# Sums of squares of nine RMS norms on four column groups of TensorE, added up by two matmuls some slots later

### What does this kernel compute?

```python
def rmsnorm(x, g):
    xf = x.astype(jnp.float32)
    r = lax.rsqrt(jnp.mean(xf * xf, axis=-1, keepdims=True) + RMS_EPS)
    return (xf * r).astype(x.dtype) * g

def macaron_half_ffn(x, g, wg, wu, wd):
    h = rmsnorm(x, g)
    return x + 0.5 * ((jax.nn.silu(h @ wg) * (h @ wu)) @ wd)
...
# D_MODEL 1024, D_FF 2816, 2048 prompt and 4 x 16 sample tokens per core
y = macaron_half_ffn(y, *ffn1)
q, k, v, u = split_projection(rmsnorm(y, mix_norm), w_in)
attn = swa(q, k, v, ...)                 # sliding window of 128, sinks, bias
ssm = s5_block(u, x0, ...)               # complex-diagonal recurrence, GELU, GLU
y = y + jnp.concatenate([attn, ssm], axis=-1) @ w_out
y = macaron_half_ffn(y, *ffn2)
...
y_out = rmsnorm(y, final_norm)
```

### What was edited?

Three kinds of norm can now be split: those of the in-projections (all five tiles), the final norms of half 0, and those of the first two tiles (2 and 3) in the last down stage. The sums before both feed-forward networks and the last two final tiles stay as they were. In a split norm the step `mp` writes four partial sums: chunk kc goes through 32 columns of the ones matrix to output partitions 32 x (kc mod 4) and up, two chunks to each group. ScalarE copies the partial sums as bf16 to one half of the norm's buffer, and VectorE writes the rest that bf16 lost to the other half. After further slots the step `ms` adds the four groups by two full-width matmuls, one for each half, and Ln takes the factor 32 that this needs. The two split `yield None` and the in-projection's own put two more slots between the squares and Ln.

```diff
...
@@ -469,11 +469,18 @@
         for _ in self.norm_fin(gi, ti, bank):
             pass
 
-    def norm_fin(self, gi, ti, bank, o=0, n=None):
+    def norm_fin(self, gi, ti, bank, o=0, n=None, split=False):
+
+
         S = self.S
         n = TT[ti][1] if n is None else n
         rb = (ti + (o > 0)) % 2
-        self.add('ms', gi, ti, bank, o, n, rb, self.bank[bank], self.rt[rb])
+        if split:
+            self.add('mp', gi, ti, bank, o, n, rb, self.bank[bank], self.rt[rb])
+            self.bank[bank] = self.rt[rb] = [(S.ln, (gi, ti, o))]
+            yield None
+            yield None
+        self.add('ms', gi, ti, bank, o, n, rb, self.bank[bank], self.rt[rb], split)
         self.bank[bank] = [(S.ln, (gi, ti, o))]
         yield None
         for kc in range(KC):
@@ -492,12 +499,12 @@
     def final_gen(self, half):
         for i, ti in enumerate(HALF[half]):
             yield None
-            yield from self.final_tile(ti, 6 + i % 2)
-
-    def final_tile(self, ti, bank, o=0, n=None):
+            yield from self.final_tile(ti, 6 + i % 2, split=True)
+
+    def final_tile(self, ti, bank, o=0, n=None, split=False):
         n = TT[ti][1] if n is None else n
         kc = 0
-        for c in self.norm_fin(3, ti, bank, o, n):
+        for c in self.norm_fin(3, ti, bank, o, n, split):
             if c is not None:
                 kc += 1
                 if kc % 2 == 0:
@@ -600,7 +607,7 @@
                 self.square(*a)
             if fin is not None:
                 fin.drain()
-            fin = Stream(self.final_tile(ti, 4 + k % 2, o, n), 1.0)
+            fin = Stream(self.final_tile(ti, 4 + k % 2, o, n, k < 2), 1.0)
         fin.drain()
 
     def main(self):
@@ -749,14 +756,19 @@
             self.add('win', half, 'q%d' % i, fr[1])
         gs = []
         for i, ti in enumerate(tiles[:2]):
-            g = self.norm_fin(1, ti, 6 + i)
+            g = self.norm_fin(1, ti, 6 + i, split=True)
             next(g)
             gs.append(g)
+        yield None
+        yield None
+        for g in gs:
+            next(g)
+            next(g)
         yield None
         for _ in gs[0]:
             yield 2.0
         if len(tiles) > 2:
-            g = self.norm_fin(1, tiles[2], 6)
+            g = self.norm_fin(1, tiles[2], 6, split=True)
             next(g)
             gs.append(g)
         bk = [4, 5]
@@ -1116,8 +1128,27 @@
         for step in self.plan.steps:
             kind, a = step[0], step[1:]
 
-            if kind == 'ms':
+            if kind == 'mp':
                 gi, ti, bank, o, n, rb, had, _ = a
+                en.wait_ge(S.const, 'eps')
+                en.after(had)
+                for kc in range(KC):
+                    g = 32 * (kc % 4)
+                    en.wait_ge(*sqtok(S, gi, kc, ti, o))
+                    mm = e.matmul(ps[bank][g:g + 32, :n], m.ones[:, 0:32], m.hs(kc, ti)[:, o:o + n], start=kc < 4, stop=kc >= 4,
+                                  skip_group_check=True)
+                mm.then_inc(*S.mp((gi, ti, o)))
+
+            elif kind == 'ms' and a[-1]:
+                gi, ti, bank, o, n, rb, _, _, _ = a
+                hl = m.rt[rb].bitcast(BF16)
+                en.wait_ge(S.mhi, (gi, ti, o))
+                en.wait_ge(S.mlo, (gi, ti, o))
+                e.matmul(ps[bank][:, :n], m.ones[:], hl[:, 0:n], start=True, stop=False)
+                e.matmul(ps[bank][:, :n], m.ones[:], hl[:, 512:512 + n], start=False, stop=True).then_inc(*S.ms((gi, ti, o)))
+
+            elif kind == 'ms':
+                gi, ti, bank, o, n, rb, had, _, _ = a
                 en.wait_ge(S.const, 'eps')
                 en.after(had)
                 for kc in range(KC):
@@ -1394,12 +1425,19 @@
                 en.after(had)
                 e.activation(out=m.hs(kc, ti)[:, o:o + n], in_=m.xs(kc, ti, o, n), func=AF.Square).then_inc(*S.sqa((gi, kc, ti, o)))
 
+            elif kind == 'mp':
+                gi, ti, bank, o, n, rb, _, rt_had = a
+                en.wait_ge(S.mp, (gi, ti, o))
+                en.after(rt_had)
+                e.activation(out=m.rt[rb].bitcast(BF16)[:, 0:n], in_=ps[bank][:, :n], func=AF.Copy).then_inc(*S.mhi((gi, ti, o)))
+
             elif kind == 'ms':
-                gi, ti, bank, o, n, rb, _, rt_had = a
+                gi, ti, bank, o, n, rb, _, rt_had, split = a
                 rt = m.rt[rb]
                 en.wait_ge(S.ms, (gi, ti, o))
-                en.after(rt_had)
-                e.activation(out=rt[:, :n], in_=ps[bank][:, :n], func=AF.Ln, bias=m.epst[:, 0:1], scale=1.0).then_inc(*S.ln((gi, ti, o)))
+                if not split:
+                    en.after(rt_had)
+                e.activation(out=rt[:, :n], in_=ps[bank][:, :n], func=AF.Ln, bias=m.epst[:, 0:1], scale=32.0 if split else 1.0).then_inc(*S.ln((gi, ti, o)))
                 en.wait_ge(S.ln, (gi, ti, o))
                 e.activation(out=rt[:, :n], in_=rt[:, :n], func=AF.Exp, scale=-0.5).then_inc(*S.rstd((gi, ti, o)))
 
@@ -1579,6 +1617,12 @@
                 en.wait_ge(*xtok(S, NORM_ST[gi], kc, ti, o))
                 en.after(had)
                 e.tensor_tensor(out=m.hs(kc, ti)[:, o:o + n], in0=x, in1=x, op=mul).then_inc(*S.sqd((gi, kc, ti, o)))
+
+            elif kind == 'mp':
+                gi, ti, bank, o, n, rb, _, _ = a
+                hl = m.rt[rb].bitcast(BF16)
+                en.wait_ge(S.mhi, (gi, ti, o))
+                e.tensor_tensor(out=hl[:, 512:512 + n], in0=ps[bank][:, :n], in1=hl[:, 0:n], op=sub).then_inc(*S.mlo((gi, ti, o)))
 
             elif kind == 'row':
                 gi, ti, kc, o, n, rb = a
```

More of the change, by code:

```diff
@@ L56 @@
 class Signals:
-    ENGINE = ('const', 'sqa', 'sqd', 'ms', 'ln', 'rstd', 'row', 'gate', 'up', 'silu', 'prod', 'down', 'res',
+    ENGINE = ('const', 'sqa', 'sqd', 'mp', 'mhi', 'mlo', 'ms', 'ln', 'rstd', 'row', 'gate', 'up', 'silu', 'prod', 'down', 'res',
               'proj', 'uev', 'qev', 'kev', 'vproj', 'vev', 'kvo', 'score', 'pexp', 'pv', 'den', 'lnd', 'rden', 'attn',
@@ L67, in __init__ @@
         self.dmas = {}
-        (self.const, self.sqa, self.sqd, self.ms, self.ln, self.rstd, self.row, self.gate, self.up, self.silu, self.prod,
+        (self.const, self.sqa, self.sqd, self.mp, self.mhi, self.mlo, self.ms, self.ln, self.rstd, self.row, self.gate, self.up, self.silu, self.prod,
          self.down, self.res, self.proj, self.uev, self.qev, self.kev, self.vproj, self.vev, self.kvo, self.score,
```

### What does the profiler show before the change?

The page is one execution under the profiler, slowest core; times in us unless marked ns, Lnnn a source line. Parts: engine busy times, 40 slices in busy tenths (PEclk is TensorE's granted clock), DMA queues, the critical chain, the costliest instruction groups (busy, mean ns, idle before and its releaser), DMA issues.

```text
span 1262.9 us, 22095 instructions; the slowest of 8 cores (1254.2 to 1262.9 us)
## 1 busy us (share of the span) xinstructions
PE 1212.5 (96%) x7738; PEld 663.1 (53%) x7738; DVE 669.1 (53%) x1382; ACT 397.9 (32%) x720; POOL 126.9 (10%) x210
## 2 busy tenths in 40 slices
PE   4999999999999999999999999999999897999997
PEld 1444444445565566655556444444445564666666
DVE  3457755363487459743551686489424551222226
ACT  3434311542223522233352124522243431101123
POOL 1112110120000000011200000000111000110000
PEclk9999999999999999999999999999999998999999
DMA  8779765495453345344484643444445096563413
GB/s 185 153 121 238 143 112 96 73 113 93 88 110 64 55 76 105 70 72 69 63 112 71 125 95 64 75 94 95 68 76 90 12 206 126 86 114 67 74 29 143
DMA packets 74827, 123.81 MB, mean 98 GB/s; under 512 B 27800, under 2 KB 42552, under 8 KB 74304
## 3 DMA queue, kind: packets, MB, share of 16 engines
q0 software_dynamic: 43632, 80.79, 41.7%
q1 hardware_dynamic: 31088, 41.61, 11.5%
HBM read 186.60 MB, written 18.58 MB: 162 GB/s over the span
## 4 chain that ended last, share of the span: by engine, by line
PE 84%; DMA 5%; DVE 4%; ACT 3%; issue 3%; DVEq 0%; SPq 0%; ACTq 0%; POOLq 0%; POOL 0%
PE ps L1143 45%; PE ps L1155 22%; PE ps L1167 2%; DMA wf<-wgu 2%; PE psy L1356 2%; PE ps L1356 2%; PE psy L1167 2%; DVE hA_s L1589 1%; PE psy L1220 1%; PE ps L1192 1%; DMA xT_s<-xT 1%; DMA wf<-wd 1%; DVE hB_s L1589 1%; PE ps L1201 1%; PE psy L1251 1%
## 5 line engine op out<-in xcount | busy, mean ns | idle before, releaser
L1143 PE MATMUL ps<-hB_s,wf 128*128 128x384 bf16 (+1 forms) x2112 | 332.4, 318 | 9.7 <-DMA wf<-wgu 6.5
L1143 PE MATMUL ps<-hA_s,wf 128*128 128x512 bf16 x1376 | 304.5, 380 | 5.0 <-DVE hA_s L1589 2.9
L1155 PE MATMUL ps<-aT_s,wf 128*128 128x512 bf16 (+4 forms) x1628 | 302.9, 342 | 2.3 <-DMA wf<-wd 2.2
L1143 PEld LDWEIGHTS ps<-hB_s,wf 128*128 128x128 bf16 x2112 | 206.4, 98 | 131.2 <-issue 15.8
L1598 DVE TENSOR_TENSOR aT_s<-ps,sg_s 128x512 bf16<-128x512 f32 (+2 forms) x220 | 130.4, 595 | 269.6 <-PE ps L1143 233.8
L1411 ACT ACTIVATE sg_s<-ps 128x512 f32<-128x512 f32 (+2 forms) x220 | 114.1, 522 | 447.5 <-PE ps L1143 441.6
L1155 PEld LDWEIGHTS ps<-aT_s,wf 128*128 128x128 bf16 x1628 | 154.8, 98 | 136.4 <-issue 11.3
L1143 PEld LDWEIGHTS ps<-hA_s,wf 128*128 128x128 bf16 x1376 | 133.9, 98 | 166.0 <-issue 11.4
L1606 DVE SCALAR_TENSOR_TENSOR xT_s<-ps,xT_s 128x512 f32<-128x512 f32 (+4 forms) x168 | 95.8, 573 | 148.8 <-PE ps L1155 148.6
L2063 POOL DMA_DIRECT2D wf<-wgu x87 | 46.5, 535 | 656.2 <-PE ps L1143 506.5
L1395 ACT ACTIVATE hB_s<-xT_s 128x384 bf16<-128x384 f32 (+3 forms) x104 | 47.4, 476 | 69.5 <-DVE xT_s L1606 46.5
(11 more groups left out here) (246 smaller groups left out, 998.0 us busy)
## 6 DMA issues: line engine op xcount, KB each, us to landing
wf<-wgu POOLq DMA_DIRECT2D x87, 512.0 KB, 6.1
wf<-wd POOLq DMA_DIRECT2D x59, 352.0 KB, 5.0
scr_tab<-hB_s SPq DMA_DIRECT2D x8, 512.0 KB, 7.8
hA_s<-scr_tab SPq DMA_DIRECT2D x16, 256.0 KB, 3.4
hB_s<-scr_tab SPq DMA_DIRECT2D x16, 256.0 KB, 4.0
yT<-xT_s SPq DMA_DIRECT2D x8, 512.0 KB, 8.7
xT_s<-xT SPq DMA_DIRECT2D x4, 768.0 KB, 8.6
wm_s<-wout POOLq DMA_DIRECT2D x12, 256.0 KB, 4.5
```

What stands on the lines that cost most here:

```text
L1143: mm = e.matmul(ps[b][:, :n], w4[:, u, kc, :], m.hs(kc, ti), start=kc == 0, stop=kc == KC - 1)
L1155: mm = e.matmul(ps[b][:, :n], w3[:, jj, :], m.as_(jj, ti)[:, o:o + n], start=jj == 0, stop=jj == NJH - 1)
```

### How long did it take before?

| | |
|---|---|
| median of 3 runs | 1265.19 us (lowest 1262.84) |
| the profiled execution | 1264.47 us, span 1262.9 us on core 1 |
| TensorE busy | 1212.5 us, 96% of the span |
| VectorE, ScalarE, GpSimd busy | 669.1, 397.9, 126.9 us |
| chain that ended last | PE 84%, DMA 5%, DVE 4%, ACT 3%, issue 3% |
| sums of squares (L1125) | 168 matmuls with the ones matrix |
| TensorE's wait for squares there | 13.6 us, on ScalarE, 8.6 us of it in one wait |

### Faster or slower?

Change in run time: -0.18%.

The changed kernel takes 1263.03 us (median), against 1265.67 us for the kernel before over the same series: a ratio of 0.9982, 95% interval 0.9975 to 0.9989. That is 2.3 us less, with 1.4 to 3.2 us inside the interval. The profiled execution took 1264.64 us, with a span of 1262.7 us on core 3. One execution's span says little here: the cores lie between 1250.3 and 1262.7 us. Stages are the better measure. They are cut at the first gate/up or down matmul of each stage, the last one ends with TensorE's last matmul, and the table gives the mean over the eight cores of one profiled execution each.

The account below looks back on a forecast made before the run. The prediction took TensorE (busy 96% of the span) as the bound: 6.6 us of columns saved, about 2 us back, sum 4.5, about 1260.7 us. Allowing for a longer cache-load wait, it said 1262 us, between 1257 and 1268.

Parts of the forecast that it names:

- Price of the columns: Split sums on TensorE: four column groups for the price of one, four of eight passes saved over 3904 columns, 6.6 us.
- About 2 us back: Before the projections, both halves: the second tile's shorter sum no longer covers the 1.3 us chain; about 2 us lost.
- in the shadow: Split norms: ScalarE's copy and VectorE's subtraction were to add nothing to the time.
- The way to the other side: Second half's recurrence starts two slots later; cache-load wait up to 6.9 us longer, net 1267.6 us; a little under half, in part.

### Why was the prediction nearly right in its time and wrong in its parts?

The forecast was a gain of about 3 us, to 1262 us, from a sum of 4.5; the kernel gained 2.3 us, to 1263.03 (ratio 0.9982, interval 0.9975 to 0.9989). That it came out so near is luck in part: the forecast took off 1.3 us for a longer wait at the cache load, which did not come, and a wait of 2.3 us that it had not foreseen, at the attention, took that place.

**The main cause.** As far as the totals tell, the whole gain comes from the final norms. With only the final norms split, and the in-projections left as before, the kernel ran at 0.9975 (0.9965 to 0.9986) of the time before, no worse than with the whole change. The in-projections' share ended at nothing, for two reasons. The two further slots moved the second half's recurrence later, and its GELU then stood in ScalarE's queue ahead of the attention's first exponentials: TensorE waited 2.32 us there on all eight cores, and that stage grew from 61.02 to 63.31 us. The two slots alone, without a split sum, gave the same wait (2.66 us); with the recurrence back in its old slot the stage was 61.01 us again and the kernel at 0.9968. And most of the passes saved in the in-projections were lost in the same stages, as told below.

**Price of the columns: right.** Eight passes became two and two adding passes. The prediction put four column groups at the price of one, by the recurrence's output matmuls. The sixteen summing matmuls of 512 columns went from 3.45 to 0.98 us, with 1.0 us for the adding, against 0.86 and 0.86 by the forecast; 1.4 us were saved there of 1.7. The Trainium skill, in "TensorE: Matmul & The Clock Gate", section "Why this matters for your kernels", says that outputs placed on different groups of 32 partitions run side by side, and gives 2.38 times the speed with three such groups. This trace agrees: 3.45 over 0.98 us is 3.5 times with four.

**"About 2 us back" in the in-projections: near in its size, wrong in its reason.** Of 3.6 us by columns (2112 columns) only 1.3 reached the stages' times (127.58 to 127.53 and 129.84 to 128.55 us), so 2.3 us went back. The reason given was that the second tile's shorter sum covers less of the chain Ln, Exp, rows, so that TensorE waits longer for the rows. It hardly did: over the stage it waited for them 1.9 to 2.2 us, 2.3 before, in half 0, and 1.2 to 1.6 us, 1.3 before, in half 1. Nor did the cover shrink. Of the two further slots one gate/up pair lies ahead of the adding matmuls and one behind them, so that in half 0 7.8 us lie between the last adding and the first projection, where 5.4 lay between the last sum and it. The rows could not use that: the first one stood in VectorE's queue behind a product that waited for ScalarE's SiLU, itself behind both tiles' Ln and Exp, and started 3.75 us after its Exp instead of 0.17. What went back is other time: in half 0, 0.5 us for the subtraction and 0.7 us for that SiLU, and in both halves the lower clock. On cores that kept the full clock the two stages fell by 0.3 and 2.3 us, 2.6 in all; the lower clock took 1.3 us of that in the mean of the cores. With the slots behind full-width sums the two stages took 126.28 and 127.87 us, shorter than with the split sums (127.53 and 128.55).

**The clock: not in the sum at all.** Around the two in-projections a lower granted clock followed the waits in 10 of 16 cases after the change (eight cores, two in-projections), in 2 of 16 before. In one stretch of 20 us it was 0.91 of 2.4 GHz on average, that is 1.2 GHz for a part of it, and cores that show it took 1.2 to 1.7 us longer over the stage. With one gate/up pair more before the second in-projection's first projection TensorE found its rows ready, the clock stayed at 1.00 on all eight cores, and the stage took 126.0 us, against 127.9 us on cores at the full clock and 129.4 to 129.5 on cores with the drop when the pair was left out (131.5 on one core that also waited for a load). In the first in-projection the same pair only moved the waits to the next tile, the clock fell on every core, and the stage grew to 130.2 us. So the saving is there to be had, but how to have it in the first half was not shown.

**ScalarE's copy and VectorE's subtraction "in the shadow": not quite.** TensorE waited for the subtraction 0.5 us (0.7 on two cores) before one adding matmul in the first in-projection, and not in the second.

**The way to the other side: right in its cause, wrong in its place.** The prediction saw that the recurrence starts two slots later, and looked for the bill at its end, in the cache load. That wait did not grow: 1.8 us in the mean of the cores before and after (2.83 us on the slowest core, 3.44 before). By then the recurrence was only one slot late: its last output matmuls started 5.6 us ahead of the next down stage, 9.0 before. The bill came earlier, at the border to the attention, where the plan flushes the GELU that is left.

**The final norms: near their columns in sum, not stage by stage.** By columns they were to bring 3.0 us (1792 columns). They brought 3.1 in the stages of the whole change. In total, splitting them brought 2.7 us against the same sums put equally late without a split (0.9975 and 0.9996 of the time before); the later place alone brought nothing that the total could tell. By stages it is uneven: the two norms among the gate/up pairs were to bring 1.7 us, and their stage fell by 2.9 (3.6 with only the final norms split); the two in the last down stage were to bring 1.3, and it fell by 0.3. In the first of these stages two waits fell with the columns: TensorE's wait for ScalarE behind the first norm, from 1.79 to 0.34 us (0.39 with the place alone), and a wait for a weight load later in the stage, from 6.1 to 4.9 us in the mean of the cores. The latter was 5.3 us in a kernel whose final norms are those of before, so it is not shown that the change moves it. In the tail the second sum gained little: its matmuls took 0.85 us instead of the 0.44 of the first, since ScalarE ended the last square 0.45 us after the sum had begun.

### What carries over to other kernels?

Where a plan spaces a chain over slots, follow every link through its engine's queue: slots put ahead of the chain's first links gave its last users nothing, because the rows stood behind another step in VectorE's queue, and they moved all that starts behind. A pair put between the rows and their users did help where the next tile's rows were ready too (126.0 us in half 1). When background work shifts by a slot or two, look at the next border of stages first, where queues are flushed and another stage's first link stands behind them. Columns saved on TensorE are worth their price only where the matmuls that follow find their inputs ready; where they would wait, the time saved comes back as a wait, and here at times as a lower clock on top. And a stage that holds a wait for a load is read from several profiles: here such a stage's mean moved by 1.0 to 1.6 us with nothing changed in it.

### What did the runs show of the hardware that was not expected?

Waits of 0.3 to 0.8 us, spread over some microseconds of projection matmuls, went ahead of a lower granted clock on part of the cores and not on others of the same execution, with the same program: after the change the stage with the first in-projection took 126.8 to 126.9 us without it and 128.0 to 128.5 us with it. The length of the waits did not tell which: in the second in-projection no core fell at 1.3 us of waits for rows before the change, and six of eight at 1.2 to 1.6 us after it. The stages that depend on no load from HBM are otherwise equal on all eight cores to about 0.2 us, so that effects of 0.3 us are read from a stage where the total spreads by 12 us over the cores.
